# A four-layer transformer with a PEER tail on eight cores: ten adaLN chunks moved from TensorE to VectorE and from SyncE's to GpSimd's queue, the last closing in another order, and the first eight expert indices alone

## The chip, the cores and the metric

The kernel runs on the 8 cores of one Trainium2 chip. There is no exchange between cores: each computes all of the first four layers for the whole sequence, and then its own 32 of the 256 tokens. The metric is the device time in microseconds of the slowest core; the median of several runs is compared.

## The reference

The input is one sequence of 256 tokens with 1024 features, all in float32. Cut to what matters:

```python
for i in range(4):                       # mixers: mla, swa, fox, mla
    y = branch(x, ...)                   # projections, 16 heads of attention, gate, output product
    x = layernorm(ALPHA * x + y, ln_g[i], ln_b[i])
mod = silu(c) @ w_ada + b_ada            # adaLN: 1024 x 6144
shift1, scale1, gate1, shift2, scale2, gate2 = split(mod, 6)
h = rmsnorm(x, g) * (1 + scale1) + shift1
x = x + gate1 * (merged(pool_mixer, moba_attention)(h) @ w_out)
h2 = rmsnorm(x, g2) * (1 + scale2) + shift2
q = h2 @ w_q                             # PEER: 8 heads, two halves of a query each
sv, si = top_k(q . sub_keys, 16)         # 16 of 128 keys for each half
cv, ci = top_k(sv[0] + sv[1], 16)        # 16 of the 256 pairs
expert = si[0][ci // 16] * 128 + si[1][ci % 16]
x = x + gate2 * sum(softmax(cv) * gelu(h2 . u[expert]) * v[expert])
```

A token needs 8 heads x 16 experts, that is 128 rows of u and v; on a core, whose 128 partitions are 32 tokens x 4 groups of heads, these are 32 gathers, each of one row of u and v (8 KB) in every partition.

## The kernel before, in words

**The weight stream.** All weights of the four layers come as pieces of 512 KB (two k-tiles of 512 columns). SyncE loads a piece into one of four raw slots (L630), ScalarE rounds it into the high part `w_hi` (L1495), and VectorE subtracts to get the low part `w_lo` (L1811). TensorE forms each product of three, high x high, low x high and high x low (L917 to L919), and then gives the piece's place in a ring of four free (`RING`). SyncE loads into a raw slot again when the low part of the piece four places before it has been made. A few low parts are GpSimd's (`POOL_PIECES`, `OPENING_SPLITS`, `LAST_SPLITS`). Here pieces are numbered from 0 in each layer. The third layer (fox) has pieces 0 to 31: v 4, q 8, k 8, gate 8, v 4, and then those of its output product. The second (swa) has 0 to 19: gate 8, k and v 4, q 8. ScalarE and VectorE go through splits and evacuations in one written order: `evacuate(unit)` splits ahead to three pieces beyond the unit's last but one, evacuates the unit and splits the next.

**adaLN.** `silu(c) @ w_ada` is spread over the attention loops of layers 0, 1 and 2: each has 8 chunks of 4 x 128x512 (4 loads of 256 KB, L639), numbered 0 to 23 over the three layers, in two alternating places of the arena. `ada_step` (L1054, its matmuls at L1062) multiplies one chunk by 128 values of silu(c), spread over 32 columns, and sums in a PSUM bank; `ADA_STEPS` says after which head. VectorE adds the bias (`take_ada`) and GpSimd stores the row to DRAM. SyncE issues the loads: the first chunk of a layer in the middle of its stream, the other seven after the first four pieces of the output product, each when the chunk two before it has been used. The remaining four pieces of the output product stand behind these in SyncE's order.

**GpSimd's order** in a layer: the adaLN bias rows (L715, four loads), and in the third layer the store of the 16 forget sums (L799) and two loads that spread them over all partitions (L715 on `x_spill`, 1 MB each), which VectorE needs for the masks; then its one split, the gates (L715 to L746), a split of the next layer's opening, the store of the adaLN row (L854), and the rows of the next norm (`ln_in`, 1 MB), when VectorE is done with the last ones. Later it issues the gathers (L870).

**Closing and opening.** At a layer's end VectorE evacuates the output product of token block 0, norms it, and while TensorE transposes and multiplies block 0 by the next layer's first four pieces, does the same for block 1. Layers 1 to 3 open with `project_opening`: all products with the high weights of block 0 first, then the low ones, the last two of them only in block 1's turn. The part after the last layer opens with `open_tail` (L1180): `opening_piece` does all three products of a piece before the next. On VectorE, `close_last` (L2052) makes the low parts of pieces 1 to 3 behind one another (1 and 2 are GpSimd's) before it norms block 1. `own_columns` (L1332) picks the core's 32 tokens, `own_queries` multiplies them with the first tail chunks.

**The experts.** For each of a core's two heads, `choose` (L2294) finds 16 keys of each half, 16 of the 256 pairs, takes the two key numbers of each pair by comparison with a row of 0 to 15 (three operations on 2 x 16 x 16), and casts 16 indices (L2323). GpSimd waits for these and issues 16 gathers, 12 of which have a place at once. VectorE, ScalarE and TensorE then follow the rows as they land (L2350, L1784, L2344, L1318).

Of the kernel before, what the change touches and what calls it, by code (L numbers as in the profile page):

```python
# [24 lines left out]
ALU = mybir.AluOpType  # L25
# [48 lines left out]
HALVED = 4  # L74

# [13 lines left out]
ADA_STEPS = dict(mla=(2, 4, 6, 8, 10, 12, 14, 17), swa=(0, 2, 4, 6, 8, 10, 12, 17), fox=(0, 2, 4, 6, 8, 10, 12, 17))  # L89
# [131 lines left out]
def build(nc, x_in, stream, ada_in, table_in, ln_in, mla_norm_in, sinks_in, wf_in, bf_in, c_in, bada_in, g1_in,  # L221
# [3 lines left out]
    with ExitStack() as ctx:  # L225
# [103 lines left out]

        def ada_place(n):  # L330
            odd = cut(26624 if layers[n // KD]["kind"] == "mla" else 19488, ADA_UNITS, COLS)
            return odd if n % 2 else cut(31488, ADA_UNITS, COLS)
# [187 lines left out]
        sixth_turned, sixth_copied = sem("sixth_turned"), sem("sixth_copied")  # L520
# [5 lines left out]
        bada_loaded, ada_used, ada_taken = sem("bada_loaded"), sem("ada_used"), sem("ada_taken")  # L526
        ada_landed = [[sem(f"ada_landed{place}_{j}") for j in range(ADA_UNITS)] for place in range(2)]
        c_silu, h_ready = sem("c_silu"), sem("h_ready")
# [83 lines left out]
        LAST_SPLITS = range(layers[-1]["out"][-1].pieces_done + 1, layers[-1]["out"][-1].pieces_done + 3)  # L612

        @block.sync
        def _(sp):
# [17 lines left out]
            def ada_weights():  # L633
                nonlocal summed
                for j in range(ADA_UNITS):
                    if summed >= 2:
                        sp.wait_ge(ada_used, ADA_UNITS * (summed - 2) + j + 1)
                    source = ada_in[KD * (ADA_UNITS * (summed // KD) + j) + summed % KD]
                    sp.dma_start(ada_place(summed)[:, j], source).then_inc(ada_landed[summed % 2][j], 16)  # L639
                summed += 1  # L640
# [5 lines left out]
            for L in layers:  # L646
                out_chunks = [at + L["chunks"] + n for n in range(2 * D // COLS)]
                for j, n in enumerate([at + n for n in L["order"]] + out_chunks[0:RING // PK]):
# [6 lines left out]
                    if j == (L["chunks"] - 1 if L["l"] == 0 else L["chunks"] // 2) and L["l"] < ADA_LAYERS:  # L655
                        ada_weights()
                    if j == L["chunks"] // 2 and L["l"] == ADA_LAYERS:
                        sp.wait_ge(ada_used, ADA_UNITS * KD * ADA_LAYERS)
                        tail_chunk(0)

                if L["l"] < ADA_LAYERS:
# [4 lines left out]
                    for _ in range(1, KD):  # L666
# [46 lines left out]
        def _(pool):  # L713
# [182 lines left out]
        def _(pe):  # L896
# [155 lines left out]
            summed = [0]  # L1052

            def ada_step(k):  # L1054

                n = summed[0]
                bank = layers[n // KD]["ada_bank"]
                if n == 0:
                    pe.wait_ge(c_silu, 1)
                for j in range(ADA_UNITS):  # L1060
                    pe.wait_ge(ada_landed[n % 2][j], 16 * (n // 2 + 1))
                    pe.matmul(banks[32 * j:32 * (j + 1), bank], c_col[:, k:k + 1].broadcast_to([P, 32]),  # L1062
                              ada_place(n)[:, j], start=(k == 0), stop=(k == KD - 1),
                              tile_position=(0, 32 * j), skip_group_check=True).then_inc(ada_used, 1)
                summed[0] += 1
# [37 lines left out]
            def attention(q, k, v, late, turned, third=None):  # L1103
# [51 lines left out]
                for i in range(HEADS + 2):  # L1155
                    if ada and i == ada[0]:
                        wait_put(pe, late[:1])
                    if i == 0 and i in ada:
                        ada_step(0)
# [5 lines left out]
                    if i and i in ada:  # L1165
                        ada_step(ada.index(i))
# [6 lines left out]
                if behind == 2:  # L1173
                    for b in range(B):
                        mm = turn_gates(KD - 2, b)
                    mm.then_inc(sixth_turned, 1)
# [3 lines left out]
            def open_tail(unit, turned):  # L1180
# [300 lines left out]
        def _(act):  # L1481
# [75 lines left out]
            def attention(kind, last=None, after_first=()):  # L1557
# [41 lines left out]
                if kind == "swa":  # L1599
                    act.wait_ge(sixth_turned, 1)  # L1600
# [858 lines left out]
```

## Time and profile before

| | |
|---|---|
| median of 3 runs (lowest to highest) | 749.58 us (747.83 to 753.79) |
| profiled execution | 752.42 us, its slowest core's span 750.6 us |
| spans of the cores | 732.2 to 750.6 us |
| busy on the slowest core (4) | TensorE 636.6, VectorE 417.8, ScalarE 342.4, GpSimd 170.4 us |
| DMA of that core | 173.7 MB, 231 GB/s |

The profile is of one execution; times are counted from its first instruction on core 4. The four layers end near 549 us, and the gathers run from 639 to 744. "Granted clock" is TensorE's, as a share of 2.4 GHz. A row of the timeline is: start, duration, engine, line, operation, out<-in, shapes, count, and in brackets the engine's idle time ahead of it with what ended that. A row of the windows is: the stretch, its length, then busy time and count of PE (matmul), PEld (weight load), DVE (VectorE), ACT (ScalarE), POOL (GpSimd), the granted clock, the DMA share and GB/s. A row of DMA issues is: tile, queue, count, KB each, and median us from issue to landing.

### The profile page before, as it was taken

How to read it: one execution, taken by the hardware profiler on the slowest of the kernel's cores; microseconds unless marked ns; L12 is line 12 of the kernel's file. 1: busy time of each engine (PE TensorE's matmuls, PEld its weight loads, DVE VectorE, ACT ScalarE, POOL GpSimd, SP SyncE). 2: the span in 40 equal slices, each digit the busy share in tenths (PEclk: the TensorE clock that was granted, in tenths of full speed). 3: DMA queues.
4: the chain of work that ended last, by engine and by line, in shares of the span. 5: the costliest groups of instructions: out<-in, count | busy, mean ns of one | idle time of the engine just before them, and what ended most of it. 6: DMA issues, size and time to landing. Idle time of an engine off the chain costs nothing.

```text
span 750.6 us, 11255 instructions; the slowest of 8 cores (732.2 to 750.6 us)
## 1 busy us (share of the span) xinstructions
PE 636.6 (85%) x4116; PEld 478.0 (64%) x4116; DVE 417.8 (56%) x972; ACT 342.4 (46%) x712; POOL 170.4 (23%) x225
## 2 busy tenths in 40 slices
PE   4999999989999999999999899999989977133333
PEld 4997756768965779998657799886866733000000
DVE  3566743754656585454644766864582424744445
ACT  3556765525478344545674355877342221200001
POOL 0107035120023230010242200825030000743320
PEclk9999999999999999999999999999878876555555
DMA  7869298678769438688894397784889895799995
GB/s 204 230 177 267 83 226 223 188 204 238 232 196 274 140 111 283 218 175 266 250 264 155 91 265 236 246 240 152 281 263 289 290 294 209 231 338 341 341 336 212
DMA packets 51703, 173.71 MB, mean 231 GB/s; under 512 B 5904, under 2 KB 14384, under 8 KB 43712
## 3 DMA queue, kind: packets, MB, share of 16 engines
q1 hardware_dynamic: 43696, 129.57, 57.9%
q0 software_dynamic: 7952, 43.42, 18.3%
q8 instruction: 33, 0.54, 0.3%
q14 instruction: 22, 0.18, 0.1%
HBM read 172.79 MB, written 0.17 MB: 230 GB/s over the span
## 4 chain that ended last, share of the span: by engine, by line
PE 67%; DMA 17%; DVE 6%; ACT 3%; issue 3%; POOL 2%; SPq 1%; POOLq 0%; DVEq 0%; ACTq 0%
PE banks L917 13%; PE banks L919 13%; PE banks L918 13%; DMA arena<-experts,raw 11%; DMA raw<-stream 6%; PE banks L1318 5%; PE banks L1062 4%; PE banks L1144 3%; PE banks L1125 3%; PE banks L1092 3%; PE banks L985 2%; PE banks L1046 2%; PE banks L1077 2%; POOL arena L870 2%; ACT w_hi L1495 1%
## 5 line engine op out<-in xcount | busy, mean ns | idle before, releaser
L1811 DVE TENSOR_TENSOR w_lo<-raw,w_hi 128x1024 fp32r<-128x1024 f32 (+2 forms) x137 | 159.2, 1172 | 135.5 <-ACT w_hi L1495 133.0
L1495 ACT ACTIVATE w_hi<-raw 128x1024 fp32r<-128x1024 f32 (+2 forms) x142 | 141.7, 1006 | 139.2 <-DMA raw<-stream 66.2
L917 PE MATMUL banks<-w_hi,xT_hi 128*128 128x512 f32 (+2 forms) x388 | 149.4, 385 | 5.5 <-ACT arena L1541 2.6
L919 PE MATMUL banks<-w_hi,xT_lo 128*128 128x512 f32 (+2 forms) x388 | 148.4, 382 | 0.0
L918 PE MATMUL banks<-w_lo,xT_hi 128*128 128x512 f32 (+2 forms) x388 | 148.2, 382 | 0.0
L1318 PE MATMUL banks<-arena,raw 128*32 128x256 f32 (+2 forms) x448 | 46.1, 533 | 73.8 <-DVE raw L2344 67.7
L917 PEld LDWEIGHTS banks<-w_hi,xT_hi 128*128 128x128 f32 x388 | 74.4, 192 | 19.2 <-DVE w_lo L1811 3.4
L919 PEld LDWEIGHTS banks<-w_hi,xT_lo 128*128 128x128 f32 x388 | 74.3, 191 | 11.6
L918 PEld LDWEIGHTS banks<-w_lo,xT_hi 128*128 128x128 f32 x388 | 74.5, 192 | 11.1
L1318 PEld LDWEIGHTS banks<-arena,raw 128*32 128x32 f32 x448 | 12.7, 137 | 106.8 <-DVE raw L2344 92.8
L870 POOL DMA_INDIRECT arena<-experts,raw x36 | 40.8, 1134 | 117.1 <-DVE raw L2323 76.8
L2350 DVE CUSTOM_DVE_ANT_0 arena<-arena 128x1024 f32<-128x1024 f32 x32 | 39.4, 1230 | 46.3 <-DMA arena<-experts,raw 46.2
L917 PE MATMUL banks<-xT_hi,w_hi 128*128 128x256 f32 x208 | 59.0, 284 | 0.0
L918 PE MATMUL banks<-xT_lo,w_hi 128*128 128x256 f32 x208 | 58.9, 283 | 0.0
L919 PE MATMUL banks<-xT_hi,w_lo 128*128 128x256 f32 x208 | 58.8, 283 | 0.0
L1576 ACT ACTIVATE scratch<-scratch,neg_max 128x128 f32<-128x128 f32 (+1 forms) x128 | 56.4, 444 | 2.1 <-DVE neg_max L1909 2.1
L1909 DVE CUSTOM_DVE_ANT_0 scratch<-banks,arena 128x128 f32<-128x128 f32 (+1 forms) x128 | 40.2, 353 | 23.3 <-PE banks L1092 19.5
L1596 ACT ACTIVATE scratch<-banks 128x512 f32<-128x512 f32 (+1 forms) x64 | 36.7, 576 | 26.3 <-PE banks L1115 11.4
L1784 ACT ACTIVATE raw<-raw 128x1 f32<-128x1 f32 x32 | 6.5, 203 | 85.3 <-DVE raw L2350 85.3
L1553 ACT ACTIVATE arena<-banks 128x512 f32<-128x512 f32 (+2 forms) x48 | 27.4, 580 | 30.5 <-PE banks L919 24.9
L917 PEld LDWEIGHTS banks<-xT_hi,w_hi 128*128 128x128 f32 x208 | 39.9, 192 | 0.5 <-issue 0.3
L918 PEld LDWEIGHTS banks<-xT_lo,w_hi 128*128 128x128 f32 x208 | 39.9, 192 | 0.1
(246 smaller groups left out, 984.3 us busy)
## 6 DMA issues: line engine op xcount, KB each, us to landing
raw<-stream SPq DMA_DIRECT2D x106, 512.0 KB, 6.0
arena<-tail SPq DMA_DIRECT2D x28, 1024.0 KB, 11.5
arena<-ada_in SPq DMA_DIRECT2D x96, 256.0 KB, 5.1
raw<-stream SPq DMA_DIRECT2D x32, 424.0 KB, 5.7
arena<-ln_in POOLq DMA_DIRECT2D x4, 1024.0 KB, 7.3
arena<-x_spill POOLq DMA_DIRECT2D x2, 1024.0 KB, 18.0
raw<-stream SPq DMA_DIRECT2D x6, 256.0 KB, 5.2
arena<-x_in SPq DMA_DIRECT2D x2, 512.0 KB, 8.0
```

The costliest lines, as they stand in the source:

```text
L870: pool.indirect_dma_start(dst, None, rows_of, bass.IndirectOffsetOnAxis(ap=place, axis=0)).then_inc(signal, 16)
L917: pe.matmul(out, stationary[0], moving[0], start=first, stop=False, **k)
L918: pe.matmul(out, stationary[0], moving[1], start=False, stop=False, **k)
L919: return pe.matmul(out, stationary[1], moving[0], start=False, stop=last, **k)
L1062: pe.matmul(banks[32 * j:32 * (j + 1), bank], c_col[:, k:k + 1].broadcast_to([P, 32]), ada_place(n)[:, j], start=(k == 0), stop=(k == KD - 1),
L1318: mm = pe.matmul(banks[group(g), bank, lo:lo + n], stationary(g), moving(g), start=first, stop=last, tile_position=(0, OWN * g), skip_grou ...
L1495: act.activation(part(w_hi[:, s]), part(half_raw(s)), ACT.Copy).then_inc(piece_hi, 1)
L1576: ins = act.activation(probs[:, g % 2, lo:hi], s_sb[:, g % 2, lo:hi], ACT.Exp, bias=neg_max[:, g % 4, b:b + 1], scale=-1.0, accum_out=row_ ...
L1596: act.activation(probsT[:, g % 2, 0:n], banks[:, 6 + g % 2, 0:n], ACT.Copy).then_inc(probsT_ready, 1)
L1811: dve.tensor_tensor(part(w_lo[:, s]), part(half_raw(s)), part(w_hi[:, s].bitcast(F32)), ALU.subtract).then_inc(piece_lo, 1)
L1909: ins = dve.tensor_tensor_reduce(s_sb[:, g % 2, lo:hi], raw_scores[:, lo:hi], added[:, lo:hi], -by, 3.0e38, ALU.add, ALU.min, neg_max[:, g ...
L2350: dve.tensor_tensor_reduce(u, u, ffn["hrep"], 1.0, 0.0, ALU.mult, ALU.add, chosen["dot"][:, j:j + 1]).then_inc(dot_ready, 1)
```

## The change

1. *adaLN.* Of the 8 chunks of layer 1, the first 4 (8 to 11), and of layer 2, the first 6 (16 to 21), are summed by VectorE in the arena (`ada_sum`): one operation on 128x512 for each quarter of a chunk, right after the split of a piece (pieces 4 to 18 and one more after them in layer 1, 4 to 27 in layer 2). TensorE adds up the result with one step of four matmuls with ones, after its own 4 or 2 chunks. These ten chunks are loaded from GpSimd's queue: four after the bias rows, and in layer 2 two more after the forget sums. A load waits until the chunk two before it has been used or added; an add waits until all four quarters of its chunk have landed.
2. *The closing of the last layer* takes the order of the others: high products first, and VectorE norms block 1 before the low parts of pieces 2 and 3; GpSimd has piece 1 alone.
3. *The first head's indices*: keys, first 8 pairs, their indices, then the other 8. GpSimd waits for 8, then 16, then 32.
4. Two pairs of semaphores become one (`last_turned`, `last_copied`).

```diff
+INDEX_PARTS = (0, TOPK // 2, TOPK)
-ADA_STEPS = dict(mla=(2, 4, 6, 8, 10, 12, 14, 17), swa=(0, 2, 4, 6, 8, 10, 12, 17), fox=(0, 2, 4, 6, 8, 10, 12, 17))
+ADA_STEPS = dict(mla=(2, 4, 6, 8, 10, 12, 14, 17), swa=(2, 6, 10, 14, 17), fox=(5, 10, 17))
+ADA_SPREAD = (0, 4, 6)
...
-        LAST_SPLITS = range(layers[-1]["out"][-1].pieces_done + 1, layers[-1]["out"][-1].pieces_done + 3)
+        LAST_SPLITS = range(layers[-1]["out"][-1].pieces_done + 1, layers[-1]["out"][-1].pieces_done + 2)
+        def load_ada(eng, n):
+            for j in range(ADA_UNITS):
+                if n >= 2:
+                    l, k = divmod(n - 2, KD)
+                    if k < ADA_SPREAD[l]:
+                        eng.wait_ge(ada_added, added_count(l, k) + j + 1)
+                    else:
+                        eng.wait_ge(ada_used, used_count(l, k) + j + 1)
+                eng.dma_start(ada_place(n)[:, j], ada_in[KD * (ADA_UNITS * (n // KD) + j) + n % KD]).then_inc(
+                    spread_landed[n % 2] if n % KD < ADA_SPREAD[n // KD] else ada_landed[n % 2][j], 16)
...
-                    if j == (L["chunks"] - 1 if L["l"] == 0 else L["chunks"] // 2) and L["l"] < ADA_LAYERS:
+                    if L["l"] == 0 and j == L["chunks"] - 1:
                         ada_weights()
...
-                    for _ in range(1, KD):
+                        summed = KD * L["l"] + ADA_SPREAD[L["l"]]
+                    for _ in range(1 if L["l"] == 0 else ADA_SPREAD[L["l"]], KD):
                         ada_weights()
...
+                if l in (1, 2):
+                    for k in range(4):
+                        load_ada(pool, KD * l + k)
                 if layers[l]["kind"] == "fox":
...
                         load(forget_mask[:, :, part], spread[:, :, block * P:(block + 1) * P], f_spread)
+                    for k in range(4, ADA_SPREAD[l]):
+                        load_ada(pool, KD * l + k)
...
             for j in range(ROWS):
-                if j % TOPK == 0:
-                    pool.wait_ge(index_ready, j // TOPK + 1)
+                if j in INDEX_PARTS:
+                    pool.wait_ge(index_ready, INDEX_PARTS.index(j) + 1)
...
+                    else:
+                        pe.wait_ge(ada_added, added_count(l, ADA_SPREAD[l] - 1) + j + 1)
+                        pe.matmul(banks[32 * j:32 * (j + 1), bank], const("ones")[:, 0:32], ada_sum(l)[:, j], start=False, stop=True,
+                                  tile_position=(0, 32 * j), skip_group_check=True).then_inc(ada_summed, 1)
...
                 for n in range(RING):
-                    opening_piece(unit, 0, n, turned)
+                    high_products(unit, 0, n, turned)
+                low_products(unit, 0, 0, 0)
                 own_columns(0)
+                low_products(unit, 0, 1, 1)
                 turn_block(1)
...
                 for n in range(RING):
-                    opening_piece(unit, 1, n, turned)
+                    high_products(unit, 1, n, turned)
+                    mm = low_products(unit, 1, n, 0)
+                    if n >= 2:
+                        mm = low_products(unit, 0, n, 0)
+                    drop_piece(mm)
...
+            def add_part(l):
+                k, j = divmod(added[0] - added_count(l, 0), ADA_UNITS)
+                n = KD * l + k
+                place, total = ada_place(n)[:, j], ada_sum(l)[:, j]
+                dve.wait_ge(spread_landed[n % 2], 16 * ADA_UNITS * ((sum(ADA_SPREAD[:l]) + k) // 2 + 1))
+                if k == 0:
+                    ins = dve.tensor_scalar(total, place, c_col[:, k:k + 1], None, ALU.mult)
+                else:
+                    dve.wait_ge(ada_added, added[0] - ADA_UNITS + 1)
+                    ins = dve.scalar_tensor_tensor(out=total, in0=place, scalar=c_col[:, k:k + 1], in1=total, op0=ALU.mult, op1=ALU.add)
+                ins.then_inc(ada_added, 1)
+                added[0] += 1
             def split_next():
+                split_one()
+                if spread[0] and done[0] - 1 in spread[0][1]:
+                    add_part(spread[0][0])
...
                 take_block(l, 1)
-                pieces_behind(out, RING)
                 norm_block(l, 1)
...
-                for u in turned[2:4]:
+                for n, u in zip((3, RING), turned[2:4]):
                     evacuate_only(u)
+                    pieces_behind(out, n)
...
+                    spread[0] = l, range(L["gate"][0].pieces_done, L["q"][1].pieces_done - 1)
...
+                    spread[0] = l, range(L["v"][0].pieces_done, L["gate"][1].pieces_done)
...
+                if i == 0:
+                    note(dve.max(cv[:, 0, 0:8], cand[:, 0]))
+                    settle()
+                    link(dve.max_index(ci[:, i, 0:8], cv[:, 0, 0:8], cand[:, 0]))
+                    indices(0, 8)
+                    link(dve.match_replace(ffn["left"][:, 0], cv[:, 0, 0:8], cand[:, 0], -3.0e38))
+                    link(dve.max(cv[:, 0, 8:], ffn["left"][:, 0]))
+                    later_places(ci[:, i:i + 1], cv, ffn["left"], 1)
+                    settle()
+                    indices(8, TOPK)
```

## Rows read from the trace of the kernel before

**Rows 1.** The cores: span and mean granted clock.
```profile
core 4: 750.6 us, clock 0.892
```
**Rows 2.** Windows of core 4: a clock drop, projections, three loops, the gathers.
```profile
77.30:80.70 3.40, 3.40 (x9) 2.64 (x8) 2.29 (x4) 2.45 (x5) 0.00 (x0) 0.50 0.78 259
162.30:200.00 37.70, 34.75 (x241) 31.85 (x239) 17.13 (x18) 17.75 (x21) 0.00 (x0) 1.00 0.83 243
213.23:246.17 32.94, 31.64 (x245) 15.97 (x246) 22.63 (x111) 25.97 (x97) 13.99 (x21) 1.00 0.83 254
283.60:354.40 70.80, 70.80 (x507) 66.24 (x505) 35.93 (x37) 34.16 (x37) 2.88 (x3) 1.00 0.80 234
366.36:398.60 32.24, 31.21 (x249) 16.25 (x249) 13.61 (x81) 23.75 (x82) 15.87 (x24) 1.00 0.88 265
492.70:523.50 30.80, 29.34 (x210) 21.75 (x209) 16.07 (x90) 25.16 (x85) 12.07 (x22) 1.00 0.65 209
640.00:744.00 104.00, 33.22 (x248) 6.32 (x248) 54.49 (x132) 9.47 (x36) 40.07 (x36) 0.50 0.96 323
```
**Rows 3.** Groups by line: adaLN matmuls in the second and third layers' loops.
```profile
L1062 PE MATMUL banks<-arena,c_col 128*32 128x512 f32 x64 | 9.9, 604 | 0.0
...
L1062 PE MATMUL banks<-arena,c_col 128*32 128x512 f32 x64 | 8.9, 604 | 0.0
```
**Rows 4.** Groups by line and shape, VectorE: 128x512 with a scalar.
```profile
L2013 DVE SCALAR_TENSOR_TENSOR arena<-arena,mean_var 128x512 f32<-128x512 f32 x6 | 4.2, 748 | 0.1
```
**Rows 5.** DMA issues between 655 and 665 us: the gathers.
```profile
arena<-experts,raw POOLq DMA_INDIRECT x5, 31.8
```
**Rows 6.** GpSimd's timeline and DMA issues, second layer's opening.
```profile
155.76 2.00 POOL L715 DMA_DIRECT2D arena<-bada_in  x4
...
mod_rows<-arena POOLq DMA_DIRECT2D x4, 2.0 KB, 3.3
...
arena<-bada_in POOLq DMA_DIRECT2D x1, 64.0 KB, 8.3
```
**Rows 7.** Timeline of VectorE and of TensorE, second layer's opening.
```profile
158.27 3.49 DVE L1811 TENSOR_TENSOR w_lo<-raw,w_hi 128x1024 fp32r<-128x1024 f32 x3
...
170.06 0.50 PE L917 MATMUL banks<-w_hi,xT_hi 128*128 128x512 f32 x1 [2.21 <-DVE w_lo L1811]
```
**Rows 8.** GpSimd's timeline and DMA issues, third layer's opening.
```profile
277.05 1.99 POOL L715 DMA_DIRECT2D arena<-bada_in  x4
...
arena<-bada_in POOLq DMA_DIRECT2D x1, 64.0 KB, 6.9
```
**Rows 9.** Around the forget sums: timeline, the second load, queues from 330 to 342.
```profile
325.59 2.38 POOL L715 DMA_DIRECT2D arena<-x_spill  x2 [2.89 <-DMA x_spill<-arena]
...
325.09 1.23 DVE L1811 TENSOR_TENSOR w_lo<-raw,w_hi 128x1024 fp32r<-128x1024 f32 x1 [1.17 <-ACT w_hi L1495]
...
335.39 1.06 ACT L1495 ACTIVATE w_hi<-raw 128x1024 fp32r<-128x1024 f32 x1 [1.20 <-PE banks L919]
...
arena<-x_spill POOLq DMA_DIRECT2D x1, 1024.0 KB, 20.6
...
q0 software_dynamic: 423, 1.67, 65.3%
q1 hardware_dynamic: 291, 1.06, 33.8%
```
**Rows 10.** TensorE's timeline at 76 us, first layer.
```profile
76.77 0.47 PE L917 MATMUL banks<-w_hi,xT_hi 128*128 128x512 f32 x1 [2.63 <-ACT arena L1541]
```
**Rows 11.** The last closing: timeline of VectorE and of TensorE.
```profile
555.78 1.23 DVE L1811 TENSOR_TENSOR w_lo<-raw,w_hi 128x1024 fp32r<-128x1024 f32 x1 [1.68 <-POOL w_lo L848]
...
562.52 1.28 PE L1040 MATMUL banks<-kept,arena 128*128 128x128 f32 x8
```
**Rows 12.** VectorE's timeline in the first head's choice.
```profile
634.86 0.41 DVE L2287 MAX8 raw<-scratch 128x8 f32<-128x256 f32 x1
636.42 0.69 DVE L2317 TENSOR_TENSOR raw<-raw,kept 128x512 f32<-128x512 f32 x1
```

More of the change, by code:

```diff
@@ L526, in build, with used_count, added_count @@
         bada_loaded, ada_used, ada_taken = sem("bada_loaded"), sem("ada_used"), sem("ada_taken")
+        ada_added, ada_summed = sem("ada_added"), sem("ada_summed")
+        def used_count(l, k):
+            return ADA_UNITS * (sum(KD - n for n in ADA_SPREAD[:l]) + k - ADA_SPREAD[l])
+        def added_count(l, k):
+            return ADA_UNITS * (sum(ADA_SPREAD[:l]) + k)
         ada_landed = [[sem(f"ada_landed{place}_{j}") for j in range(ADA_UNITS)] for place in range(2)]
+        spread_landed = [sem(f"spread_landed{place}") for place in range(2)]
         c_silu, h_ready = sem("c_silu"), sem("h_ready")
@@ L634, in ada_weights @@
                 nonlocal summed
[L635 to L639, printed above, removed]
+                load_ada(sp, summed)
                 summed += 1
@@ L1165, in attention @@
                     if i and i in ada:
-                        ada_step(ada.index(i))
+                        ada_step(l, ada.index(i))
                     if 1 <= i <= HEADS:
@@ L2170, in _ @@
                         evacuate(u)
+                    add_part(l)
+                    spread[0] = ()
                     attention("swa", HD ** -0.5, attn["turned"], l,
@@ L2315, in choose @@
-                link(dve.tensor_copy(place, cpart[:, :, i]))
-                every = [P, 2, TOPK, TOPK]
-                link(dve.tensor_tensor(eq, place.unsqueeze(3).broadcast_to(every),
-                                       const("iota")[:, 0:TOPK].unsqueeze(1).unsqueeze(1).broadcast_to(every), ALU.is_equal))
-                link(dve.tensor_tensor(eq, eq, keys_of.unsqueeze(2).broadcast_to(every), ALU.mult))
-                link(dve.tensor_reduce(picked, eq, AX.X, ALU.add))
-                expert = chosen["expert"][:, TOPK * i:TOPK * (i + 1)]
@@ L2322, in choose, with indices @@
-                link(dve.scalar_tensor_tensor(out=expert, in0=picked[:, 0], scalar=float(NKEYS), in1=picked[:, 1], op0=ALU.mult, op1=ALU.add))
-                dve.tensor_copy(index[:, TOPK * i:TOPK * (i + 1)], expert).then_inc(index_ready, 1)
+                def indices(lo, hi):
+                    part = slice(lo, hi)
+                    note(dve.tensor_scalar(cpart[:, 0, i, part], ci[:, i, part], 4, None, ALU.logical_shift_right))
+                    link(dve.tensor_scalar(cpart[:, 1, i, part], ci[:, i, part], 15, None, ALU.bitwise_and))
+                    place, eq, picked = (chosen[name][:, mine, part] for name in ("place", "eq", "pick"))
+                    link(dve.tensor_copy(place, cpart[:, :, i, part]))
+                    every = [P, 2, hi - lo, TOPK]
+                    link(dve.tensor_tensor(eq, place.unsqueeze(3).broadcast_to(every),
+                                           const("iota")[:, 0:TOPK].unsqueeze(1).unsqueeze(1).broadcast_to(every), ALU.is_equal))
+                    link(dve.tensor_tensor(eq, eq, keys_of.unsqueeze(2).broadcast_to(every), ALU.mult))
+                    link(dve.tensor_reduce(picked, eq, AX.X, ALU.add))
+                    expert = chosen["expert"][:, TOPK * i + lo:TOPK * i + hi]
+                    link(dve.scalar_tensor_tensor(out=expert, in0=picked[:, 0], scalar=float(NKEYS), in1=picked[:, 1], op0=ALU.mult, op1=ALU.add))
+                    dve.tensor_copy(index[:, TOPK * i + lo:TOPK * i + hi], expert).then_inc(index_ready, 1)
@@ new lines, in choose @@
+                note(dve.tensor_copy(keys_of, si[:, mine]))
+                if i == 0:
[8 more added lines that the diff above has]
+                    indices(8, TOPK)
+                else:
+                    best(cv, ci[:, i:i + 1], cand, ffn["left"], 1)
+                    later_places(ci[:, i:i + 1], cv, ffn["left"], 1)
+                    settle()
+                    indices(0, TOPK)
```

53 lines of the change are left out of this document (28 added, 25 removed).

## The prediction, made before the changed kernel was run

> **What bounds the kernel now.** I read the cores first, then the windows, then the timeline of single stretches, then the DMA issues with their time to landing. The cores [rows 1]: core 4 ends last, and the profiled execution's 752.42 us stand 1.8 us over its span; the median of the runs is 749.58 us, 2.8 us less. All sums below are of core 4 in that execution, and the difference is added to the median. The windows [rows 2] show TensorE filling the projections (70.80 of 70.80 us in the third layer's, 34.75 of 37.70 in the second's) and almost filling the two attention loops that the change touches (31.64 of 32.94 and 31.21 of 32.24), so time taken from TensorE there counts in full until another engine is the limit, and time in which TensorE lacks a piece is lost for good. The last 104 us are the expert rows: TensorE 33.22, DMA share 0.96. That stage ends earlier only if it begins earlier.
>
> **The change, part by part.**
>
> *Fewer matmul steps in two attention loops.* The second layer goes from eight adaLN steps to four and a step with ones, the third from eight to two and one. A step costs 9.9 / 8 = 1.24 us in the one loop and 8.9 / 8 = 1.11 in the other [rows 3], so TensorE is relieved of 3 x 1.24 + 5 x 1.11 = 9.3 us. ScalarE sets a floor: it is busy 25.97 and 23.75 us in these loops. In the last layer's loop, which has no adaLN steps, it fills 25.16 of 30.80, or 82%, and if it can be no denser, the loops shrink to 31.7 and 29.0, which gives 4.6 [rows 2]. I take 8.0, nearer to TensorE, because TensorE is the fuller of the two in all three loops. SyncE's late pieces of the output product are issued sooner, since they queue behind fewer adaLN loads; that gives nothing, as TensorE has no gap there now.
>
> *The forty adds on VectorE.* Each is an operation on 128x512, 0.75 us by the nearest row [rows 4]. Sixteen are 12 us on top of 17.13 in 37.70, twenty-four are 18 on top of 35.93 in 70.80 [rows 2]: as work they hide beside TensorE's. If that cover were gone, they would cost up to 30 us. What does not hide is the wait in front of them. An add stands right behind the split of a piece, in VectorE's own order, and waits until all four quarters of its chunk have landed. Queued behind it are all later splits; behind these wait TensorE's next piece and, through the raw slots, SyncE's next stream load. So the question is when the chunks land. They are issued by GpSimd, in its order, and its transfers keep their order: 31.8 us pass from issue to landing when gathers pile up [rows 5]. GpSimd's own waits for earlier adds (chunks 10, 11, 18, 19) cost nothing: their adds are over eight pieces after the first, while what stands behind those waits, the forget sums and the gates, comes later.
>
> *Second layer, first chunk (chunk 8).* I count a layer's pieces from 0. GpSimd reaches it after the norm rows and the four bias rows, at 157.76, and needs 2.0 us for four issues. The last bias row lands at 157.26 + 8.3 = 165.6 [rows 6]. Behind it comes 1.05 MB; at the stretch's 243 GB/s [rows 2] that is 4.3 us: landed at 169.9. VectorE is at the first add at 160.6, after the second of the three splits that begin at 158.27 (pieces 3, 4, 5). Piece 5 is then split at 169.9 + 0.75 + 1.23 = 171.9 instead of 161.8. In the trace TensorE ends piece 5 at 170.06 - 2.21 = 167.85 and begins piece 6 at 170.06, after a gap for the late stream [rows 7]. A piece is 2.9 us (24 pieces in 70.80 [rows 2]), so it is through piece 4 at 165.0, stalls for 6.9 us, and begins piece 6 at 171.9 + 2.9 = 174.8. **Cost 4.7.** Bounds: if the chunk lands 3.3 us after its last issue, as the small stores of this queue do [rows 6], it is there at 163.1 and piece 5 by 165.1: 0. If the stream takes half of the DMA meanwhile, 8.6 us in place of 4.3: 9.0. I take the rate of the row.
>
> *Third layer, first chunk (chunk 16).* The same order: bias rows until 279.04, the last landed at 278.54 + 6.9 = 285.4 [rows 8]; 1.05 MB at 234 GB/s are 4.5, so 289.9, and piece 5 is split at 291.9. TensorE ends piece 4 at 283.6 + 2.9 = 286.5. **Cost 5.4**, nothing being lost there now; from 0 (landed at 284.4) to 9.9.
>
> *Third layer, fifth chunk (chunk 20).* It is issued after the two loads of the forget sums, so from 327.97 on. VectorE arrives at its add at 326.3, after the split of piece 20 that starts at 325.09 [rows 9]. The two loads are 1 MB each; the second lands at 326.8 + 20.6 = 347.4. They get the DMA more to themselves in the new kernel, because pieces from 25 on are not asked for while VectorE waits: from 330 to 342 the queue moved 1.67 of its 2.1 MB with 65.3% of the engines [rows 9], so all of it would need some 10 us of all the engines, and with the pieces still in flight I put its end at 341.5. The chunk follows at 234 GB/s: 346.0. Piece 21 is split at 348.0; TensorE had done piece 20 at 335.39, when ScalarE takes its slot [rows 9]. **Cost 12.6.** Bounds: 0 if the chunk does not queue (330.0 + 3.3 + 2.0 = 335.3); 18.5 if the forget loads land no sooner than now.
>
> The row first: while both queues were full, from 330 to 342, GpSimd's had 65.3% of the engines' time and SyncE's 33.8%. The Trainium skill, "DMA: Bandwidth & Descriptors", section "SWDGE vs HWDGE vs iDMA", says that an engine serves the software and the hardware rings in turn. By equal turns the chunks at the two openings would land at their late bound, 9.0 and 9.9 in place of 4.7 and 5.4, and the sum would be 8.8 us more; by the row, the stream is the one that gives way. I stay with the row.
>
> *The clock.* A gap of 2.63 us that ended at 76.77 was followed by 3.4 us, from 77.3 to 80.7, at a granted 0.50 (1.2 GHz of 2.4) [rows 2, 10]; the gap of 2.21 at 170.06 was not. The three stalls are 6.9, 5.4 and 12.6 us, all longer. 3.4 us at half speed lose 1.7: **5.1 for three**, from 0 to 8.
>
> *The closing of the last layer.* The second block's norm no longer waits for GpSimd's split (1.68) and VectorE's own (1.23) [rows 11], so its features come some 2.6 us sooner. On core 4 TensorE starts on them at 562.52 with no gap, coming from its own work, and the two products have as many matmuls as before: 0. Up to 0.8 where a core waits there. The two splits now follow the evacuations; they are needed after the 168 matmuls of the queries, a cover of 9 us. VectorE's copy of the own columns moves to within about 1 us of the point where TensorE wants it; without that cover, 1 us lost. The wait on ScalarE, which is behind the stream, stays.
>
> *The first eight indices.* The gathers begin when the index lands. What goes from ahead of it is a replace, a second maximum and a second search, each at the price of a maximum over 256, 0.41, and half of three operations on 512 columns, 0.69 each [rows 12]: 1.23 + 1.03 = 2.2 by this; 1.2 if a narrower operation is no shorter, 2.6 with the pauses between them. No gather is under way until then, and the first eight keep GpSimd busy for longer than the second half of the indices takes, so it counts in full.
>
> **Sum.** 4.7 + 5.4 + 12.6 + 5.1 - 8.0 - 2.2 = 17.6 us more: 752.42 + 17.6 = 770.0 for the profiled execution, 749.58 + 17.6 = 767.2 on the median.
>
> **The rivals.** *In time:* the chunks don't queue, and all three land at their early bounds. Then only the gains are left: 749.6 - 10.2 = 739.4. It decides from 163.1, 284.4 and 333.3 on. For it: the shared engines are not full at every moment (0.83 and 0.80 [rows 2]), and a chunk that is 3 us late costs 3, not 10. Against it: gathers and bias rows land in the order of issue in all the rows that I have. *Only the forget loads stand in the way:* at the two openings the stream is as late as the chunk anyway, and 12.6 + 1.7 remain: 749.6 + 14.3 - 10.2 = 753.7, no change that can be told. For it: the gap of 2.21 which core 4 has now. Against it: core 4 has none at the third layer's opening. *The stream starves as well:* late bounds everywhere, 9.0 + 9.9 + 18.5 + 8 - 10.2 = 35 more, 785. Against it: one stall frees the DMA for what follows. That a chunk is added before it has landed is excluded by the waits.
>
> **How the numbers follow.** Forecast 0.62 (its own range 757 to 778, from the clock, ScalarE's floor and one of the landings), in time 0.17, only the forget loads 0.15, starved 0.06. The range 744 to 780 leaves out most of the first rival and most of the last. A measurement of this kernel tells about 1% (7.5 us) from no change: faster by more has most of "in time", 0.15; within it 0.18, nearly all from "only the forget loads"; slower by more 0.67.
>
> **What would show it.** The adds' lines of VectorE wait for DMA before the first add of chunks 8, 16 and 20, by some 9, 8 and 20 us; TensorE has gaps of about 7, 5 and 12 us in the two projections, with the granted clock at 0.50 behind them; the two loops are some 29.5 and 27.5 us; GpSimd's first gather comes 2 us sooner after the first maximum over 256. If the chunk behind the forget sums lands within 5 us of its issue, the largest term is wrong; if TensorE has no gap over 2 us in the third layer's projection, the forecast is, and the kernel is faster.

## The result and the profile after

The changed kernel takes 771.70 us (median of 4 runs, 769.36 to 775.07) against 749.09 us (4 runs, 747.83 to 753.79): ratio 1.0298, 95% interval 1.0254 to 1.0341. It is slower, by some 22 us. The forecast was 767.2 us, from 744 to 780. In some executions the cores of one die show a lower granted clock and end some per cent later; the ratios leave these out and the medians in us do not, so the two can differ a little.

The cores first. In each fence below, the columns are those explained ahead of the prediction.

```profile
core 1: 768.6 us, clock 0.893
core 4: 749.6 us, clock 0.908
```

The slowest core is now core 1, and core 4, on which the prediction was worked out, is the fastest: it ends 1.0 us sooner than before [rows 1]. Whoever compares core 4 alone sees no change. In the profiled execution of before, cores 4 and 5 alone have a granted clock of 0.81 from 532 us on, outside its short records at 0.50; no core has that in the one of after. So what follows compares stretches, by the median over the eight cores, each from the first to the last product of the weight stream in it (for a loop, from the end of one stretch to the start of the next). A layer's stretch begins with the output product of the layer before.

| us, median of 8 cores | before | after |
|---|---|---|
| second layer's opening and projection | 85.9 | 94.8 |
| second layer's attention loop | 33.4 | 30.3 |
| third layer's opening and projection | 119.8 | 143.2 |
| third layer's attention loop | 32.3 | 28.0 |
| last opening | 69.1 | 65.4 |
| from there to the first gather | 37.6 | 35.6 |
| gathers to the end | 108.9 | 109.9 |

The two stretches with adds lose 8.9 and 23.4 us, the loops give 7.4 back. Where the loss sits is in VectorE's and TensorE's timelines; these are the first adds of chunks 8, 16 and 20 on core 4, and the product that TensorE begins behind each:

```profile
165.47 0.49 DVE L1866 TENSOR_SCALAR arena<-arena,c_col 128x512 f32<-128x512 f32 x1 [7.72 <-DMA arena<-ada_in]
288.03 0.49 DVE L1866 TENSOR_SCALAR arena<-arena,c_col 128x512 f32<-128x512 f32 x1 [8.05 <-DMA arena<-ada_in]
347.92 0.75 DVE L1869 SCALAR_TENSOR_TENSOR arena<-arena,c_col 128x512 f32<-128x512 f32 x1 [16.36 <-DMA arena<-ada_in]
```
```profile
167.15 0.80 PE L951 MATMUL banks<-w_hi,xT_hi 128*128 128x512 f32 x1 [4.88 <-DVE w_lo L1853]
289.70 0.58 PE L951 MATMUL banks<-xT_hi,w_hi 128*128 128x256 f32 x1 [5.09 <-DVE w_lo L1853]
349.86 0.80 PE L951 MATMUL banks<-w_hi,xT_hi 128*128 128x512 f32 x1 [9.27 <-DVE w_lo L1853]
```

VectorE stands 7.7, 8.1 and 16.4 us in front of an add, TensorE 4.9, 5.1 and 9.3 behind it. On the eight cores TensorE's stalls are 4.9 to 9.9, 4.7 to 9.9 and 8.3 to 11.5 us (medians 7.8, 7.0 and 9.7). No other add of the forty waits over 1 us on any core.

These stalls, with the half speed that goes with them, are nearly all that the two stretches lose. TensorE's waits on core 1, the slowest, from the second layer's opening to its loop (us in total, times, longest):

```profile
PE banks L951 <- DVE w_lo L1853: 9.4, 1, 9.4
PE banks L1113 <- ACT arena L1591: 1.0, 1, 1.0
```

Outside the three stalls TensorE idles 2.2 to 2.3 us in the second layer's stretch on every core. In the third's it is 1.2 us on six cores, and 3.3 and 3.5 on cores 0 and 1. In the kernel before, these stretches have 2.2 to 4.9 and 1.2 to 1.8 us of idle time.

The windows of core 4, answering to [rows 2]: the second layer's projection, the two loops, and the three clock records at half speed.

```profile
162.00:200.00 38.00, 33.12 (x228) 30.90 (x227) 25.96 (x33) 16.78 (x19) 4.30 (x8) 0.91 0.94 285
214.20:244.50 30.30, 28.50 (x223) 15.47 (x224) 23.72 (x111) 25.64 (x97) 14.19 (x22) 1.00 0.43 140
383.80:411.80 28.00, 26.20 (x210) 15.19 (x209) 13.68 (x81) 23.10 (x82) 15.81 (x24) 1.00 0.24 90
164.30:171.20 6.90, 4.05 (x10) 3.19 (x11) 5.73 (x8) 2.42 (x3) 1.97 (x4) 0.51 0.93 265
287.20:294.10 6.90, 4.39 (x20) 4.40 (x21) 6.07 (x9) 2.11 (x2) 1.71 (x4) 0.51 0.86 275
345.30:355.50 10.20, 5.64 (x13) 4.46 (x14) 7.58 (x9) 0.12 (x1) 0.00 (x0) 0.50 0.68 194
```

Two things are to be seen. TensorE falls to half speed while it still stalls and stays there afterwards: the part in which it works is its busy time, 4.05, 4.39 and 5.64 us, of which half is lost, 7.0 us in all (the medians of the eight cores are 1.9, 2.0 and 2.4 us). And the DMA share: in the projection it went from 0.83 to 0.94, in the loops from 0.83 to 0.43 and from 0.88 to 0.24. The change carries 4.2 and 6.3 MB of chunks into the two projections, where each had 1.05 MB before (on core 4 SyncE loads chunk 8 from 173.8 to 182.6 us and chunk 16 from 303.8 to 312.0). As long as the adds wait, these bytes cost TensorE next to nothing beside the three stalls; what they cost when nobody waits, the experiments show.

The first eight indices: the first maximum over 256 and the first gather, of before and then of after (core 4).

```profile
633.59 0.43 DVE L2278 MAX8 raw<-raw 128x8 f32<-128x256 f32 x1
...
639.26 1.04 POOL L870 DMA_INDIRECT arena<-experts,raw  x1 [76.80 <-DVE raw L2323]
```
```profile
635.86 0.42 DVE L2397 MAX8 raw<-raw 128x8 f32<-128x256 f32 x1
...
639.37 1.05 POOL L904 DMA_INDIRECT arena<-experts,raw  x1 [65.84 <-DVE raw L2393]
```

From one to the other it is 5.67 us before and 3.51 after, 2.16 less, the same to 0.02 on every core.

### The profile page after: what moved, and what is told of

Same layout as the page of the kernel before. It is cut to its first block, busy times and chain, and to the rows that moved or that the text cites. A ratio compares the mean times of both kernels' runs of the same rounds, so it can differ in the third digit from the quotient of the medians.

```text
span 768.6 us, 11208 instructions; the slowest of 8 cores (749.6 to 768.6 us)
## 1 busy us (share of the span) xinstructions
PE 628.3 (82%) x4052; PEld 476.0 (62%) x4052; DVE 443.3 (58%) x1021; ACT 341.0 (44%) x712; POOL 193.1 (25%) x264
## 4 chain that ended last, share of the span: by engine, by line
PE 48%; DMA 30%; DVE 7%; ACT 6%; POOL 4%; issue 4%; SPq 1%; POOLq 0%; ACTq 0%; DVEq 0%
DMA raw<-stream 10%; DMA arena<-experts,raw 10%; PE banks L951 9%; PE banks L953 9%; PE banks L952 9%; DMA arena<-ada_in 5%; DMA arena<-tail 3%; PE banks L1360 3%; PE banks L1180 3%; PE banks L1128 2%; DVE w_lo L1853 2%; PE banks L1161 2%; PE banks L1080 2%; ACT w_hi L1537 2%; PE banks L1039 2%
## 5 line engine op out<-in xcount | busy, mean ns | idle before, releaser
L1537 ACT ACTIVATE w_hi<-raw 128x1024 fp32r<-128x1024 f32 (+2 forms) x142 | 142.3, 1006 | 182.6 <-DMA raw<-stream 94.6
L1360 PE MATMUL banks<-arena,raw 128*32 128x256 f32 (+2 forms) x448 | 44.7, 516 | 65.2 <-DVE raw L2431 59.4
L904 POOL DMA_INDIRECT arena<-experts,raw x36 | 44.9, 1248 | 107.0 <-DVE raw L2393 69.8
L951 PEld LDWEIGHTS banks<-xT_hi,w_hi 128*128 128x128 f32 x208 | 41.3, 199 | 10.5 <-DVE w_lo L1853 7.6
L953 PEld LDWEIGHTS banks<-xT_hi,w_lo 128*128 128x128 f32 x208 | 41.1, 198 | 0.0
## 6 DMA issues: line engine op xcount, KB each, us to landing
arena<-ada_in POOLq DMA_DIRECT2D x40, 256.0 KB, 10.5
```

The costliest lines, as they stand in the source:

```text
L904: pool.indirect_dma_start(dst, None, rows_of, bass.IndirectOffsetOnAxis(ap=place, axis=0)).then_inc(signal, 16)
L951: pe.matmul(out, stationary[0], moving[0], start=first, stop=False, **k)
L953: return pe.matmul(out, stationary[1], moving[0], start=False, stop=last, **k)
L1360: mm = pe.matmul(banks[group(g), bank, lo:lo + n], stationary(g), moving(g), start=first, stop=last, tile_position=(0, OWN * g), skip_grou ...
L1537: act.activation(part(w_hi[:, s]), part(half_raw(s)), ACT.Copy).then_inc(piece_hi, 1)
```

## Experiments

All ratios are to the kernel before, run on the same chip. "The changed kernel" is the one of the diff above. Stretches are again medians of eight cores.

### The adds without their waits, and without their loads

First, the adds read other data, so that they wait for nothing (the adaLN sums lack ten chunks):

```diff
-                place, total = ada_place(n)[:, j], ada_sum(l)[:, j]
-                dve.wait_ge(spread_landed[n % 2], 16 * ADA_UNITS * ((sum(ADA_SPREAD[:l]) + k) // 2 + 1))
+                place, total = const("ones")[:, 0:1].broadcast_to([P, COLS]), ada_sum(l)[:, j]
```

> Forty adds on VectorE as in the changed kernel, and the same loads on GpSimd's queue, but the adds read a column of ones in place of the chunk, so they need not wait for it (ten of the 24 chunks are left out of the adaLN sums; each load waits for the landing of the one two before it instead). Theory of the wait: the three stalls of TensorE (5 to 10, 5 to 10 and 8 to 12 us in the changed kernel) are gone, none above 2.5 us is left in the second and third layers' projections, and only the gains remain: 735 to 741 us, ratio 0.982 to 0.99. Rival, traffic: the chunks on GpSimd's queue make the stream late whether or not anybody waits for them; stalls of 3 us and more remain in both openings and behind the forget sums, 752 to 765 us. Rival, work: the 40 operations of VectorE themselves (30 us) make the splits late; TensorE then has many gaps of 0.3 to 1 us behind low parts, 745 to 760 us.

Measured: 766.23 us, ratio 1.0207 (1.0147 to 1.0267). Then the same without the ten chunks' loads:

> As the run with adds of other data, and the ten chunks are not loaded at all (left out: their loads and their part of the sums; the forty operations of VectorE, the steps with ones and the rest of the change stand). Measured by the median over the eight cores from the first to the last product of a stretch: second layer's opening and projection 85.9 us before, 94.8 changed, 92.5 with adds of other data; the third layer's 119.8, 143.2 and 132.4. Theory of traffic (what the run with other data left is 1 and 1.5 MB more per 10 us on the DMA engines, not VectorE's work): 85 to 87 and 119 to 122 us, and the whole 735 to 741 us, ratio 0.980 to 0.990. Rival, work: the forty operations delay the splits; 90 to 93 and 127 to 133 us are left, 746 us or more.

Measured: 740.67 us, ratio 0.9887 (0.9843 to 0.9932).

| us | before | changed | no waits | no waits, no loads |
|---|---|---|---|---|
| second layer's stretch | 85.9 | 94.8 | 92.5 | 85.1 |
| third layer's stretch | 119.8 | 143.2 | 132.4 | 119.8 |

The theory that taking the waits away gives all of it back falls: without them, most of the second layer's loss stands and half of the third's. (In the execution without waits, cores 4 to 7 ended sooner than 0 to 3; on them alone the stretches are 92.4 and 128.4.) The forty operations cost nothing, as the last column shows. What is left goes away with the loads, so it is their traffic. ScalarE's waits on core 1 from the second layer's opening to its loop, first with the loads and then without (us in total, times, longest):

```profile
ACT w_hi L1538 <- DMA raw<-stream: 22.3, 12, 5.5
ACT w_hi L1538 <- PE banks L954: 11.0, 3, 7.4
```
```profile
ACT w_hi L1532 <- PE banks L948: 20.2, 9, 5.3
...
ACT w_hi L1532 <- DMA raw<-stream: 2.0, 3, 1.4
```

With the chunks on the way ScalarE waits for the stream 12 times, 22.3 us; without them it waits for TensorE to give slots free, as a stream that is ahead does. By itself that is no loss: in the changed kernel ScalarE waits for the stream 18.8 us in this stretch on core 4, and TensorE has no wait there over 1.0 us but its one stall. TensorE's own waits in the run with the loads, same core and window:

```profile
PE banks L1114 <- issue: 3.7, 1, 3.7
PE banks L952 <- DVE w_lo L1854: 2.2, 3, 0.9
```

The loss is in a few gaps: behind low parts that come late, and ahead of the loop's first products at 204.7 us, which begin when VectorE has done the evacuation that stands behind the splits of the late pieces in its order (203.71 to 204.58).

### The chunks behind the forget sums, ahead of them

```diff
+                    for k in range(4, ADA_SPREAD[l]):
+                        load_ada(pool, KD * l + k)
                     pool.wait_ge(f_ready, 1)
...
-                    for k in range(4, ADA_SPREAD[l]):
-                        load_ada(pool, KD * l + k)
```

> The changed kernel with chunks 20 and 21 issued by GpSimd ahead of the store and the two loads of the forget sums, not behind them; all else as it is. Theory of the queue's order: chunk 20 lands within 8 us of its issue and long before VectorE reaches its add, the third stall (8 to 12 us) and the clock drop behind it are gone, the forget sums land some 4 us later and are still 10 us and more ahead of their use; 10 to 14 us less than the changed kernel: 757 to 762 us, ratio 1.011 to 1.018. Rival, full engines: the DMA engines are so full at that point that the chunk is late whichever load goes first; a stall of over 5 us stays there and the time is 766 us or more. Rival, the sums: the masks come late, and the third layer's loop starts with a wait of 4 us or more.

Measured: 756.67 us, ratio 1.0104 (1.0046 to 1.0162); the third layer's stretch 129.2 us instead of 143.2, its loop still 28.0. DMA issues between 320 and 329 us on core 4, the four quarters of chunk 20:

```profile
arena<-ada_in POOLq DMA_DIRECT2D x4, 256.0 KB, 6.6
```

In the changed kernel, eight quarters and the second load of the sums, issued from 333 us on:

```profile
arena<-ada_in POOLq DMA_DIRECT2D x8, 256.0 KB, 11.3
arena<-x_spill POOLq DMA_DIRECT2D x1, 1024.0 KB, 13.0
```

So the third stall is the queue's order: 14.0 us of the stretch, and 14.5 of the whole by the two ratios. No add waits there, and in this stretch TensorE idles only 1.2 us outside the stall at the opening. GpSimd had been idle for 22 us ahead of the sums. The sums themselves land later than was expected, 368.2 us in place of 345.3 on core 4, and the loop does not suffer.

### The first chunk of a layer, from SyncE in the loop before

```diff
+SYNC_FIRST = (0, 1, 1, 0)
...
                     for _ in range(1 if L["l"] == 0 else ADA_SPREAD[L["l"]], KD):
                         ada_weights()
+                    for k in range(SYNC_FIRST[L["l"] + 1]):
+                        load_ada(sp, KD * (L["l"] + 1) + k)
...
-                    for k in range(4):
+                    for k in range(1, 4):
                         load_ada(pool, KD * l + k)
```

> The changed kernel with chunks 8 and 16 alone loaded by SyncE, behind its last adaLN load of the layer before, so in the attention loops, whose DMA share fell from 0.82 to 0.43 and from 0.89 to 0.24; their adds wait for no late landing. The chunks behind the forget sums stay as they are. Theory (the waits at the two openings are what costs, and the loop has room): both opening stalls (5 to 10 us) are gone or under 2.5 us, the second layer's stretch is 86 to 90 us in place of 94.8, the third's 133 to 137 in place of 143.2, 755 to 760 us, ratio 1.008 to 1.015. Rival, traffic: without the wait the stream starves as with adds of other data, 92 and 140 us, 764 to 769 us.

Measured: 765.88 us, ratio 1.0197 (1.0132 to 1.0261); stretches of 90.1 and 138.9 us. No add waits at either opening, and no stall there is over 2.8 us. So moving the two chunks gives back 4.7 and 4.3 us, and 90.1 is still 5.0 above the 85.1 without loads: the stretches came out between the theory and its rival, the time within the rival's. Neither figure is the price of a wait alone. The move takes 1.05 MB out of each projection too, and in the third layer chunk 20's stall grows from 9.7 to 12.4 us (medians), so the 4.3 are what is left after that.

### Three moves, and two of them

Three moves: chunks 8, 16 and 17 by SyncE as above (`SYNC_FIRST = (0, 1, 2, 0)`), chunk 9 by GpSimd behind the first layer's gates, 20 and 21 ahead of the sums.

> The changed kernel with chunks 8, 16 and 17 loaded by SyncE in the loops before, chunk 9 by GpSimd ahead of the closing of the first layer, and chunks 20 and 21 ahead of the forget sums. Theory: no stall over 2.5 us in the two projections, stretches of 86 to 89 and 120 to 125 us, the loops at 30.3 and 28.0 us, 738 to 746 us, ratio 0.985 to 0.996. Rival, traffic: with 2 MB in the second and 4 MB in the third layer's projection still beside the stream, whose DMA share was 0.83 and 0.80 without them, 4 and 8 us stay: 748 to 753 us, ratio 0.998 to 1.005.

Measured: 739.84 us, ratio 0.9896 (0.9851 to 0.9941): 1% less than before, and 4% less than the changed kernel; stretches of 85.9 and 120.8 us, loops of 30.3 and 28.1, no add waiting. Two of its cores (one with the longest span), and the windows of core 1: the second layer's stretch, its projection, and the third layer's stretch.

```profile
core 1: 736.6 us, clock 0.907
...
core 5: 724.8 us, clock 0.921
```
```profile
128.00:215.30 87.30, 83.13 (x507) 72.46 (x505) 59.65 (x84) 38.77 (x46) 17.54 (x28) 1.00 0.83 256
164.00:203.00 39.00, 37.77 (x260) 34.80 (x260) 28.86 (x37) 19.67 (x23) 4.33 (x8) 1.00 0.94 291
245.70:369.90 124.20, 120.55 (x724) 105.64 (x722) 86.20 (x112) 56.62 (x65) 21.07 (x34) 0.99 0.82 238
```

The projection has the DMA share of the changed kernel, 0.94, and TensorE is busy 37.77 of 39.00 us in it. Full engines alone are no loss; a piece that holds TensorE up is. To tell that from the waits, one move was taken back: chunks 9 and 17 go on GpSimd's queue again, and still no add waits.

> The kernel of the run with three moves without one of them: chunks 9 and 17 go back to GpSimd's queue, behind 8's and 16's old places. No add then waits for its chunk at either opening or behind the sums, as with three moves, but 3 MB instead of 2 fall into the second layer's projection and 5 instead of 4 into the third's. Theory of traffic: by the rows of before the DMA has room for some 1.8 MB (0.83 at 243 GB/s over 37.7 us) and 4.1 MB (0.80 at 234 GB/s over 70.8 us); what is above it costs 1.05 MB at 290 GB/s, 3.6 us, in each: stretches of 89 to 91 us (85.9 with three moves) and 123.5 to 126 us (120.8), TensorE idle there 5 to 7 us and no add waiting; 745 to 750 us, ratio 0.996 to 1.003. Rival, waits alone: since no add waits, both stretches stay within 1.5 us of 85.9 and 120.8, 738 to 743 us.

Measured: 746.58 us, ratio 0.9989 (0.9958 to 1.0020); stretches of 90.6 and 124.7 us, TensorE idle in them 6.0 and 4.8 us (median), no add waiting. The rival, waits alone, is out. The second layer's part of this kernel is that of the run with the first chunks from SyncE, and its stretch came out at 90.1 there and 90.6 here. The runs in one table; measured is the stretch above the one without loads, 85.1 and 119.8.

| second layer / third layer | MB of chunks in the projection | measured, us |
|---|---|---|
| before | 1.05 / 1.05 | 0.8 / 0.0 |
| three moves | 2.1 / 4.2 | 0.8 / 1.0 |
| two moves | 3.1 / 5.2 | 5.5 / 4.9 |
| no waits, all chunks | 4.2 / 6.3 | 7.4 / 12.6 |

On cores 4 to 7 the last entry is 7.3 / 8.6. From three moves to two, one chunk of 1.05 MB more costs 4.7 and 3.9 us; at the projection's 291 GB/s its transfer is 3.6. That part of the theory fits. Its room of 1.8 and 4.1 MB does not: the shares 0.83 and 0.80 of [rows 2] had before's own 1.05 MB in them, so two moves put only 2.1 and 4.2 MB on top, 0.3 and 0.1 more than that room, and by the sum they would have lost 1 us at most. Nor does the mean share tell loss from no loss: on core 1 it is 0.94 in the second layer's projection with three moves, and 0.95 with two, where TensorE is busy 36.32 of 39.00 us. In the third layer all gaps of TensorE over 1.9 us with two moves lie from 293 to 319 us, in the first half of the projection, so the moment of a load may count as much as the amount; the runs do not separate the two.

### The closing and the indices alone

The kernel before with the new `open_tail`, `close_last` and `LAST_SPLITS` alone:

> The kernel before with the new order of the last closing alone. The prediction's step: no gain, 0 to -0.8 us, ratio 0.999 to 1.000. Rival, from the medians of the eight cores in the two profiles (from the first to the last product of that stage 69.2 us before and 65.4 after, 66.8 and 65.1 on core 0 or 4, which had no lower clock there): it gives 2 to 4 us, ratio 0.995 to 0.997, and TensorE's wait ahead of the second block's products and the clock drop behind it are smaller on most cores.

Measured: 749.93 us, ratio 1.0019 (0.9978 to 1.0059): no difference that can be told, and the rival's 2 to 4 us are out. The kernel before with `INDEX_PARTS` and the new `choose` alone:

> The kernel before with the first eight indices alone, and nothing else of the change. The prediction's step: the first gather is issued 2.2 us (1.2 to 2.6) sooner after the first maximum over 256, and the end comes as much sooner: ratio 0.9965 to 0.9985. Rival: the gathers are bound by the DMA (share 0.96 in that stage), and what the first one gains is given back by the last, so that the stage from first gather to end is 1 to 2 us longer: ratio 0.999 to 1.001.

Measured: 747.63 us, ratio 0.9978 (0.9939 to 1.0016); from the maximum to the gather 3.50 us on all cores, and the gathers' stage 108.9 us, as before. The ratio is where the step puts it, but its interval holds 1 as well. Both together, adaLN as before:

> The kernel before with the new closing and the first eight indices, and adaLN as before. The prediction's steps: closing 0, indices -2.2 us, ratio 0.9965 to 0.998. Rival, from the two profiles' medians (69.1 to 65.4 us in the last opening, 37.6 to 35.6 from its last product to the first gather): 4 to 6 us less, ratio 0.992 to 0.995.

Measured: 745.69 us, ratio 0.9944 (0.9915 to 0.9972), some 4 us less: within the rival's range, with an interval that reaches into the step's. What the closing's part in it may be, only the stage can say. TensorE's waits in the last opening, on one core each with no more than one clock record of 3.4 us at 0.50 there: the old closing (core 3 of the run with the indices alone; its stage is 66.8 us, its first wait of 2.17 lies ahead of this window) and the new one (core 2 of the changed kernel, 64.7).

```profile
PE banks L986 <- POOL w_lo L849: 1.0, 1, 1.0
PE banks L1041 <- DVE arena L2050: 0.8, 1, 0.8
```
```profile
PE banks L1074 <- DVE arena L2116: 2.2, 1, 2.2
PE banks L1039 <- ACT xT_hi L1595: 0.2, 1, 0.2
```

In the old order TensorE waits 1.0 us for GpSimd's low part and 0.8 for the second block's features; in the new order neither is there (on core 5 of the changed kernel 0.5 us of the second remain). With one clock record of 3.4 us and no other lower clock, the stage is 66.7 to 66.8 us on three cores of before and of the run with the indices, and 64.7 to 65.7 (median 65.1) on five of the changed kernel: 1.7 us. In the run with the closing alone one core has just that record, and 65.7 us; in the run with both, one, and 65.2. So on such cores the stage is 1.0 to 1.7 us shorter; in the whole time that is not shown. The rest of the 69.1 to 65.4 is not the new order: cores 4 and 5 of before stand at 0.81 there, and TensorE's wait for ScalarE ahead of the first block's products is up to 4.1 us in the profile of before, up to 4.9 in that of the closing alone, and up to 1.4 in the changed kernel's.

## Why the prediction came out as it did

| step | predicted, us | in the changed kernel, us | given back by a move, us |
|---|---|---|---|
| chunk 8 with its clock drop | +6.4 | +8.9 (second layer's stretch) | 4.7 (first chunk from SyncE) |
| chunks 16 and 20 with theirs | +7.1 and +14.3 | +23.4 (third layer's stretch) | 4.3 (the same) and 14.0 (chunks ahead of the sums) |
| VectorE's forty adds | 0 | 0 (no loads) | |
| two loops | -8.0 | -7.4 | |
| indices | -2.2 | -2.2 | |
| closing | 0 | -1.0 to -1.7 (its stage alone) | |
| sum | +17.6 | +21.0 to +21.7 | |

The medians of the whole differ by 22.6 us; the gathers' stage, which is in no row, took 1.0 us more.

*Right.* The waits are where they were put: the first add of chunks 8, 16 and 20 and no other, 7.7, 8.1 and 16.4 us on core 4 against 9, 8 and 20. Three stalls of TensorE with the clock drops behind them are the loss, as was forecast. The reason of the largest term, the order of GpSimd's queue, is shown: 14.3 us were put, and 14.0 came back when that order was changed. The loops, the indices and the cover of the adds held.

*Mis-sized: "I take the rate of the row".* By it chunks 8 and 16 were to land 4.3 and 4.5 us behind the last bias row. On core 4 they land 4.6 and 4.4 behind it, and TensorE stalls 4.9 and 5.1 us (6.9 and 5.4 were put). On the eight cores they land 4.6 to 7.7 and 4.4 to 8.5 behind it (medians 6.3 and 5.9), and the stalls have medians of 7.8 and 7.0 us. With the half speed behind them, chunk 8 costs 8.9 us of the stretch where 6.4 were put, chunk 16, by the medians, 8.9 where 7.1 were, and chunk 20 12.1 where 14.3 were. So two terms are too small and the third too large; that they partly cancel is luck, and so is what core 4 hides: there, where the sum was made, the two stretches grew by 3.8 and 19.5 us against 6.4 and 21.4.

*Not asked: what stays when nobody waits.* The prediction read the DMA share of the projections, 0.83 and 0.80, to date a landing. It had the starving stream only as a rival at 0.06, and there as later landings. In the changed kernel that was enough, since TensorE loses next to nothing there but the stalls. But a stall's length is not what its removal gives. Of the 9.7 us by which the second layer's stretch is above the one without loads, 4.7 come back with the first chunk moved; with no waits at all, 7.4 and 12.6 us stay, because the chunks still make the stream late. The rival "only the forget loads stand in the way" had a part of this, a stream that is as late as the chunk; it was wrong that nothing more remains.

*Wrong: the closing at 0.* It was read on core 4, whose clock stood at 0.81 in that stage and which shows no gap ahead of the second block. On cores 0, 2 and 3 of the same execution TensorE waits 0.8 us there for the second block's features, on core 0 also 1.0 us for GpSimd's low part. In the run with the closing alone no core has either wait. The gain, 1.0 to 1.7 us of that stage, is too small for the whole time to show.

*The queues.* While both queues were full at the second layer's opening, from 158 to 166 us, the changed kernel's core 4 shows equal shares of the engines' time:

```profile
DMA packets 774, 2.64 MB, mean 330 GB/s; under 512 B 129, under 2 KB 129, under 8 KB 774
...
q1 hardware_dynamic: 339, 1.26, 50.6%
q0 software_dynamic: 435, 1.38, 50.0%
```

At the third layer's opening, from 278 to 288 us, GpSimd's queue has 49.1% and SyncE's 47.1. The Trainium skill, "DMA: Bandwidth & Descriptors", section "SWDGE vs HWDGE vs iDMA", has each DMA engine go round between the queues that the two kinds of issue feed. These two windows agree with that, and not with the 65.3 to 33.8% of [rows 9], with which the prediction stayed. On the other seven cores, over 12 us at the second layer's opening, GpSimd's queue has 47.5 to 59.3% and SyncE's 28.7 to 52.7. The late landing that was worked out from equal shares, 8.6 and 9.0 us behind the last bias row, came in part: on core 4, where the 2.64 MB went at 330 GB/s and not at the row's 243, not at all, and by the medians, 6.3 and 5.9 us, less than half of the way from the row's 4.3 and 4.5.

*The clock.* Three drops cost 7.0 us on core 4 against 5.1. The records at half speed are 6.9, 6.9 and 10.2 us long in place of the row's 3.4, but they begin inside the stall, and only 4.05, 4.39 and 5.64 us of them are work.

## What to carry to other kernels

Before a load is moved, ask two things, not one: when it lands for the one who waits, and whom its bytes make late in the stretch that they move to. The mean DMA share did not answer the second here: at 0.83, with one chunk in it, the second layer's projection took one more chunk at no cost, and two more at 4.7 us. A wait that covers another lateness gives back less than its length when it is removed. A load that waits for nothing belongs in the stretch with an idle DMA and ahead of any load on its queue that is issued later and needed later. When a stage is read for a gain, read it on a core whose clock is undisturbed.

## What was not expected of the hardware

The two cores of a pair (0 and 1, 2 and 3, 4 and 5, 6 and 7) end 7.5 to 14.8 us apart in all four runs of the changed kernel, and which one is late changes from run to run; in the profiled execution with three moves it is 7.9 to 8.7. In the profile of before it is 2.7 to 10.5. Whether the two take it from each other, and by what, was not tried.
